# First head's operands of the prompt attention loaded during the new tokens' attention, and the state rows copied at that stage's start

**Profiler page.** How to read it: one execution, slowest core, us unless ns; L and a number is a source line. 1 busy time by engine, 2 the same in 40 slices (tenths; PEclk the granted TensorE clock), 3 DMA queues, 4 the chain that set the end, 5 groups by cost and what they waited for, 6 DMA issues and landing times. The chain is left out here.

```text
span 2574.8 us, 44989 instructions
## 1 busy us (share of the span) xinstructions
PE 2260.5 (88%) x13982; PEld 1844.6 (72%) x13982; DVE 1213.6 (47%) x1854; ACT 799.2 (31%) x1362; POOL 708.9 (28%) x771
## 2 busy tenths in 40 slices
PE   8999994798896729889898899697999999999998
PEld 2444442798883427666776677486999999999998
DVE  1778785333323226666666676663111111145554
ACT  2122221333320015554555555322111111133332
POOL 1999995565523311221122211000000000000000
PEclk9999996699997859998989998898999999999999
DMA  7688886644442494554455433322111111122210
GB/s 260 203 263 266 264 256 211 145 123 113 112 132 63 119 220 125 157 143 114 118 154 144 131 108 99 108 82 88 48 45 49 45 45 49 45 74 75 71 34 26
DMA packets 322993, 317.03 MB, mean 123 GB/s; under 512 B 133290, under 2 KB 230996, under 8 KB 322476
## 3 DMA queue, kind: packets, MB, share of 16 engines
q1 hardware_dynamic: 260108, 244.11, 32.2%
q0 software_dynamic: 18336, 43.32, 7.1%
q10 hardware_dynamic: 44368, 27.40, 3.7%
HBM read 283.00 MB, written 36.44 MB: 124 GB/s over the span
## 5 line engine op out<-in xcount | busy, mean ns | idle before, releaser
L234 POOL TENSOR_TENSOR key_products<-key_pages,sb_q_rows 128x512 f32<-128x512 f32 x256 | 342.2, 1376 | 78.0 <-DMA key_pages<-in_cache_sb_kv 57.0
L382 PE MATMUL pp<-w_in_sb,xT_sb 128*128 128x512 f32 (+3 forms) x864 | 354.3, 570 | 6.1 <-DMA w_in_sb<-in_w_in 6.1
L2089 PE MATMUL pg<-h_turned_hi,w_gu_hi 128*128 128x344 f32 x1056 | 338.1, 320 | 10.2 <-DVE h_turned_lo L2137 10.2
L2091 PE MATMUL pg<-h_turned_hi,w_gu_lo 128*128 128x344 f32 x1056 | 338.2, 320 | 0.0
L2090 PE MATMUL pg<-h_turned_lo,w_gu_hi 128*128 128x344 f32 x1056 | 337.9, 320 | 0.0
L382 PEld LDWEIGHTS pp<-w_in_sb,xT_sb 128*128 128x128 f32 (+1 forms) x864 | 156.1, 183 | 194.9 <-issue 187.7
L2200 POOL DMA_DIRECT2D out_y_prompt<-y_rows x32 | 17.5, 545 | 905.6 <-DVE y_rows L2258 905.6
L1021 POOL TENSOR_SCALAR late<-late 128x128 f32<-128x128 f32 (+3 forms) x64 | 105.2, 1644 | 552.1 <-DVE late L1283 552.1
L2132 DVE TENSOR_TENSOR w_gu_lo<-late,w_gu_hi 128x512 fp32r<-128x512 f32 x88 | 60.9, 692 | 402.2 <-ACT w_gu_hi L2102 402.2
L2218 PE MATMUL py<-w_down_hi,act_hi 128*128 128x256 f32 x704 | 202.4, 287 | 16.6 <-DVE w_down_lo L2275 16.6
L2089 PEld LDWEIGHTS pg<-h_turned_hi,w_gu_hi 128*128 128x128 f32 x1056 | 199.4, 189 | 10.7 <-issue 10.0
(11 more groups left out here) (295 smaller groups left out, 4730.3 us busy)
## 6 DMA issues: line engine op xcount, KB each, us to landing
key_pages<-in_cache_sb_kv SPq DMA_DIRECT2D x256, 256.0 KB, 3.1
late<-in_cache_sb_kv SPq DMA_DIRECT2D x256, 256.0 KB, 3.0
late<-in_w_gate_up SPq DMA_DIRECT2D x88, 256.0 KB, 2.9
late<-in_cache_nsa_kv POOLq DMA_DIRECT2D x256, 64.0 KB, 2.6
late<-in_cache_nsa_kv SPq DMA_DIRECT2D x256, 64.0 KB, 2.6
late<-in_w_down SPq DMA_DIRECT2D x4, 2816.0 KB, 10.9
w_in_sb<-in_w_in SPq DMA_DIRECT2D x5, 2048.0 KB, 17.2
scratch_T_hi<-turned_hi ACTq DMA_DIRECT2D x8, 896.0 KB
```

Of the source, the lines that this page charges most:

```text
L234: eng.tensor_tensor(prod[:, m % PR], kr[:, m % KR], qb[:, b % 2], ALU.mult).then_inc(multiplied, 1)
L382: mm = eng.matmul(pp[0:R, m % 4, 0:b - a], xT[:, u, k, 0:R], w[:, k, a:b], start=(k == 0), stop=(k == KT - 1))
L2089: eng.matmul(pg[:, e, c, 0:CW], w_hi[:, h, j, :], hT_hi[:, k, cols], start=k == 0, stop=False)
L2091: mm = eng.matmul(pg[:, e, c, 0:CW], w_lo[:, h, j, :], hT_hi[:, k, cols], start=False, stop=k == KT - 1)
```

**Old kernel.**

- Time, median of 3 runs: 2581.02 us (2566.75 to 2590.02)
- The profiled execution's own time: 2576.74 us
- Its span in the profile: 2574.8 us
- PE busy: 2260.5 us (88%)
- DVE busy: 1213.6 us (47%)
- ACT busy: 799.2 us (31%)
- POOL busy: 708.9 us (28%)
- DMA moved: 317.03 MB, mean 123 GB/s
- PE busy, 900 to 960 us: 13.6 us

**Reference program.**

```python
top_val, top_idx = lax.top_k(score, min(N_SEL, nb))      # blocks chosen per new token
ks = gather(kb, top_idx); vs = gather(vb, top_idx)       # their keys and values
...
win_all = jnp.concatenate([s_win, win_s], axis=1)        # state rows, one row shifted
...
z = jnp.einsum('bthd,bshd->bhts', q, k) * HEAD_DIM ** -0.5
mask = k_pos[None, :] < q_pos[:, None]
log_1m = jnp.where(mask, jax.nn.log_sigmoid(-z), 0.0)
suffix = lax.cumsum(log_1m, axis=3, reverse=True) - log_1m
a = jnp.where(mask, jnp.exp(jax.nn.log_sigmoid(z) + suffix), 0.0)
...
return (yp, ys, nsa_p, nsa_s, sb_p, sb_s, win_keep_p, win_all[:, dseq:])
```

**Patch.** The loads of the first head's rows (`head0`), of the selected and window keys (`keys0`) and of the new tokens' scores (`z_s`) are issued in `attend_new`, ahead of its gathers, into buffers that both stages share. The masks are loaded and converted in `compress`. The copy of the state rows moves from the end of the SyncE queue to the GpSimd queue ahead of its gathers. To make room, several tiles of `attend_new` become views of `late`. In `attend_prompt` the value rows `vx` move from the SyncE queue to the ScalarE queue, and the load of the second head waits for them.

```diff
@@ compress @@
+        g["early"] = ExitStack()
+        right = lambda n, s, t: g["early"].enter_context(nc.sbuf_tensor(n, s, t, side="right"))
+        g.update({"masks": right("masks_b", [P, 3, P], BF16), "cmask": right("cmask_b", [P, TILES, 64], BF16),
+                  "identb": right("ident_b", [P, P], BF16), "rowok": right("rowok", [P, 1], F32)})
...
             # gpsimd
                 load_pages(eng, "pool")
+                eng.tensor_copy(g["identb"][:, :], ident[:, :])
+                eng.wait_ge(masks_loaded, 32)
+                eng.tensor_copy(g["masks"][:, :, :], masksf)
+                eng.tensor_copy(g["cmask"][:, :, :], cmaskf)
...
             # sync
                 load_pages(eng, "sync")
+                eng.dma_start(masksf, io["c_masks"]).then_inc(masks_loaded, 16)
+                eng.dma_start(cmaskf, io["c_cmask"]).then_inc(masks_loaded, 16)
+                eng.dma_start(g["rowok"][:, :], io["c_rowok"]).then_inc(ready_for_decode, 16)
@@ attend_new @@
-        kT = sb("keys_turned", [P, 2, 1024])
+        kT = late[:, 4096:6144].rearrange("p (u n) -> p u n", u=2)
...
             # sync
                 for b in range(1, NB, 2):
                     forced(eng, b)
+                for i, t in enumerate((T_KS, T_KW)):
+                    eng.dma_start(keys0[0:HD, i].bitcast(F32), turned_rows["T_hi"][:, t:t + 2, :]).then_inc(keys0_loaded, 16)
+                    eng.dma_start(keys0[HD:P, i].bitcast(F32), turned_rows["T_lo"][:, t:t + 2, :]).then_inc(keys0_loaded, 16)
+                eng.wait_ge(o_done, 1)
+                eng.dma_start(late[:, 8192:10240], g["z_s"]).then_inc(z_loaded, 16)
                 eng.wait_ge(ids_set, 1)
                 gather(eng, 0, range(NB))
-                eng.dma_start(io["win_s_out"][:, 0:WINDOW - 1, :], io["state"][:, 1:WINDOW, :]).then_inc(outs_stored, 16)
-                eng.dma_start(io["win_s_out"][:, WINDOW - 1, :], io["win_new"]).then_inc(outs_stored, 16)
...
                 eng.wait_ge(outs_stored, 32)
+                eng.wait_ge(keys0_loaded, 64)
+                eng.wait_ge(z_loaded, 16)
+                eng.wait_ge(head0_loaded, 160)
             # gpsimd
                 for b in range(0, NB, 2):
                     forced(eng, b)
+                eng.dma_start(io["win_s_out"][:, 0:WINDOW - 1, :], io["state"][:, 1:WINDOW, :]).then_inc(outs_stored, 16)
+                eng.dma_start(io["win_s_out"][:, WINDOW - 1, :], io["win_new"]).then_inc(outs_stored, 16)
                 eng.wait_ge(ids_set, 1)
                 gather(eng, 1, range(NB))
             # scalar
+                for name, part, t in (("qs", "T_hi", T_QS), ("qs_lo", "T_lo", T_QS), ("qn", "T_hi", T_QN), ("qn_lo", "T_lo", T_QN)):
+                    for half in range(2):
+                        eng.dma_start(head0[name][HD * half:HD * half + HD, :].bitcast(F32), io[part][t * HD:t * HD + HD, :]).then_inc(head0_loaded, 16)
+                for half, part in enumerate(("T_hi", "T_lo")):
+                    eng.dma_start(head0["ks"][HD * half:HD * half + HD, :].bitcast(F32), io[part][T_KB * HD:T_KB * HD + HD, :]).then_inc(head0_loaded, 16)
                 eng.wait_ge(cmp_max, 1)
@@ attend_prompt @@
             # sync
-                for half in range(2):
-                    eng.dma_start(qs[HD * half:HD * half + HD, 0].bitcast(F32), q_rows).then_inc(first_loaded, 16)
-                eng.dma_start(masksf[:, :, :], io["c_masks"]).then_inc(masks_loaded, 16)
-                eng.dma_start(cmaskf[:, :, :], io["c_cmask"]).then_inc(masks_loaded, 16)
-                eng.dma_start(rowok[:, :], io["c_rowok"]).then_inc(masks_loaded, 16)
-                eng.dma_start(late[:, 8192:10240], g["z_s"]).then_inc(z_loaded, 16)
                 eng.dma_start(tri[:, :], io["c_tri"]).then_inc(dec_loaded, 16)
                 eng.dma_start(diag[:, :], io["c_diag"].rearrange("a h d -> a (h d)")).then_inc(dec_loaded, 16)
                 load_values(0, 0)
-                for j in range(2):
-                    eng.dma_start(vx[:, 0, :, j, 0:HD], io["nsa_p"]...).then_inc(vx_loaded, 16)
-                    eng.dma_start(vx[:, 1, :, j, 0:HD], io["win_p"]...).then_inc(vx_loaded, 16)
                 load_values(1, 1)
             # gpsimd
-                load_head(0, 0, slice(6, 10))
+                eng.wait_ge(vx_loaded, 64)
                 load_head(1, 1)
             # tensor
-                eng.wait_ge(consts_set, 1)
...
                     if zero(N) and m == 1:
                         eng.wait_ge(vx_loaded, 64)
+                        eng.wait_ge(ones_set, 1)
             # scalar
-                for dst, part, t in ((ks[0:HD], "T_hi", T_KB), (ks[HD:P], "T_lo", T_KB), (qs_lo[0:HD], "T_lo", T_QS), (qs_lo[HD:P], "T_lo", T_QS)):
-                    eng.dma_start(dst[:, 0].bitcast(F32), io[part][t * HD:t * HD + HD, :]).then_inc(first_loaded, 16)
-                for i, t in enumerate((T_KS, T_KW)):
-                    eng.dma_start(kT[0:HD, i].bitcast(F32), turned_rows["T_hi"][:, t:t + 2, :]).then_inc(keys_loaded, 16)
-                    eng.dma_start(kT[HD:P, i].bitcast(F32), turned_rows["T_lo"][:, t:t + 2, :]).then_inc(keys_loaded, 16)
+                for j in range(2):
+                    eng.dma_start(vx[:, 0, :, j, 0:HD], io["nsa_p"]...).then_inc(vx_loaded, 16)
+                    eng.dma_start(vx[:, 1, :, j, 0:HD], io["win_p"]...).then_inc(vx_loaded, 16)
                 eng.preload_act_table_set("natural_log_exp_and_others")
             # vector
-                eng.wait_ge(masks_loaded, 48)
-                eng.memset(vx[:, :, :, :, HD:HD + 1], 1.0)
-                eng.tensor_copy(identb[:, :], ident[:, :])
-                eng.tensor_copy(masks[:, :, :], masksf[:, :, :])
-                eng.tensor_copy(cmask[:, :, :], cmaskf[:, :, :]).then_inc(consts_set, 1)
-                eng.tensor_scalar(gates[:, 0, 0:24:3], gates[:, 0, 0:24:3], rowok[:, 0:1], None, ALU.mult)
+                eng.memset(ones[:, :], 1.0)
+                eng.memset(vx[:, :, :, :, HD:HD + 1], 1.0).then_inc(ones_set, 1)
```

More of the change, by code:

```diff
@@ L528, in compress @@
         kc, vc, wk, d = g["kc"], g["vc"], g["wk"], g["dec"]
-        ready_for_decode = sem("decode_tables_loaded")
+        masksf = g["late"][:, 10240:10624].rearrange("p (m j) -> p m j", m=3)
+        cmaskf = g["late"][:, 10624:11136].rearrange("p (t c) -> p t c", t=TILES)
+        ready_for_decode, masks_loaded = sem("decode_tables_loaded"), sem("masks_loaded")
         def load_quarter(eng, who, b, h):
@@ L606, in _ @@
                     eng.dma_start(wk[:, b], io["state"][b].rearrange("(t p) e -> p t e", p=P)).then_inc(ready_for_decode, 16)
-                eng.wait_ge(ready_for_decode, 16 * 19)
+                eng.wait_ge(ready_for_decode, 16 * 20)
             @block.tensor
@@ L847, in attend_prompt @@
         RING, COLS4 = 8, 4
-        kT = sb("kT_sel_win", [P, 2, KVH, SEQ], F32R)
+        kT = g["keys0"]
         vx = sb("v_sel_win", [P, 2, TILES, KVH, HD + 1])
[L852 to L856, removed]
-        vs = sb("v_sb", [P, 2, TILES, HD])
[L858 to L863, removed]
+        pair = lambda n: (g["head0"][n], sb(n + "_head1", [P, SEQ], F32R))
+        qn, qs, qn_lo, qs_lo, ks = map(pair, ("qn", "qs", "qn_lo", "qs_lo", "ks"))
+        vs = sb("v_sb", [P, 2, TILES, HD])
+        masks, cmask, identb = (g[k] for k in ("masks", "cmask", "identb"))
         nm = sb("minus_max", [P, 64])
@@ L892, in attend_prompt @@
         orow = sb("o_row", [1, 512])
-        masks_loaded, vx_loaded, dec_loaded, consts_set, pool_steps = map(sem, ("masks_loaded", "vx_loaded", "dec_consts_loaded", "consts_set", "pool_steps"))
+        vx_loaded, dec_loaded, ones_set, pool_steps = map(sem, ("vx_loaded", "dec_consts_loaded", "ones_set", "pool_steps"))
         sb_loaded = [sem("sb_head_loaded0"), sem("sb_head_loaded1")]
@@ L896, in attend_prompt @@
         values_loaded = [sem("values_loaded0"), sem("values_loaded1")]
-        keys_loaded = sem("sel_win_keys_loaded")
-        first_loaded = sem("first_sb_head_loaded")
         names = ("qk_done", "max_done_a", "z_copied", "log_done", "relu_done", "scan_done", "logw_ready", "exp_done", "stick_done",
@@ L903, in attend_prompt @@
         v_loaded = [sem(f"v_loaded{r}") for r in range(RING)]
-        z_loaded = sem("z_loaded")
         names = ("logged", "softplus_done", "cum_done", "logw_done", "weights_done",
@@ L950, in load_values @@
                     eng.dma_start(vs[:, u], v.rearrange("p t o d -> p t (o d)")).then_inc(values_loaded[u], 16)
-                q_rows = io["T_hi"][T_QS * HD:T_QS * HD + HD, :]
-                for half in range(2):
-                    eng.dma_start(qs[HD * half:HD * half + HD, 0].bitcast(F32), q_rows).then_inc(first_loaded, 16)
-                eng.dma_start(masksf[:, :, :], io["c_masks"]).then_inc(masks_loaded, 16)
-                eng.dma_start(cmaskf[:, :, :], io["c_cmask"]).then_inc(masks_loaded, 16)
```

(58 more changed lines are left out.)

**Outcome.** Change in run time: -0.75%.

The kernel after takes 2560.99 us (median of 20 runs, 2552.5 to 2574.36); before, 20 runs gave 2579.97 us (2566.75 to 2592.59). The ratio is 0.9925, 95% interval 0.9908 to 0.9941: about 19 us or 0.75% faster. The profiled span fell from 2574.8 to 2554.9 us.

The account below looks back on a forecast made before the run. The prediction took transfers, not arithmetic, to set the pace at the seam between the new tokens' and the prompt's attention. It summed 2581 - 32 (seam gain) + 2 (early transfers' cost) to about 2550 us, range 2533 to 2573.

Parts of the forecast that it names:

- The gain at the seam: Between new tokens' and prompt's attention: scores need no load, value rows land near 922 instead of 954.6 us; about 32 us saved.
- The state copy gave nothing directly: End of the first stage: moving the state copy gains nothing directly, because the last result, not the copy, ends that stage.
- the cost of the early transfers: New tokens' attention: 9.7 MB go ahead of the gathers, 39 us of transfers, yet the stage ends within 2 us of before.
- the gathers are limited by issue, so the late start should be caught up: New tokens' attention: 72 gathers on one queue take 78 us to issue, so starting late should add at most 2 us.
- some 20 us of them: Start of the gathers, 804.67 us: of 39 us of moved transfers at 251 GB/s, some 20 come after it.
- The other side: New tokens' attention: gathers queue behind all moved transfers, issue stalls, the stage ends 39 us later, the gain is lost: 2588 us.

**Why the prediction was right in sign and too large in size.**

I forecast 2550 us, 31 us less than before, and 2560.99 us came, 19 us less than the 2579.97 us of before in the same series. That is inside the range of 2533 to 2573, but 12 us of the gain didn't come: it is 0.75%, where I had given 0.58 to more than 1% and 0.36 to within 1%.

**The gain at the seam was right.** The seam is where the prompt's attention follows the new tokens' attention. I expected the scores to wait for no load and the value rows to land about 14 us after the seam, 32 us saved. Measured from the first issue of the prompt's attention to the first product with the value rows, 46.7 us became 12.7: 33.9 us saved. TensorE's wait of 29.7 us for the masks became one of 5.2 us that ends at the seam, and its wait of 12.1 us for the selected keys is gone (2.5 us for VectorE stand there now). These 33.9 us are the main cause of the speedup, and with the state copy put back behind the gathers they show nearly undiminished: 2556.06 us against 2588.22, ratio 0.9876, 32 us less.

**The state copy gave nothing directly, as I said.** With it alone moved ahead of the gathers, the new tokens' stage changed by 0.5 us (130.56 to 131.02). The kernel's ratio was 0.9971 (0.9942 to 0.9999), so a small gain that the stage doesn't show isn't excluded.

**The step that failed is the cost of the early transfers.** I put it at 2 us, by the step "the gathers are limited by issue, so the late start should be caught up". It cost 12.7: the stage grew from 130.6 to 143.2 us, 12.0 of it because the 72 gathers of the SyncE queue were issued in 90.10 us instead of 78.09. The inference is backwards. A chain that issues without a pause, one gather every 1.08 us, has no slack in which to catch up; only transfers that land late, but were issued on time, could be caught up. In each kernel measured, the next stage's first issue followed the last of these gathers by 24.6 to 27.8 us, so what their issue loses the stage loses. And issue did stall: single gathers on that queue, 0.60 us each before, took up to 4.27 us from 808 to 831 us, while the moved transfers were still running. The trace of before held a warning that I didn't read: after the seam, with the DMA engines as busy as they get there (share 1.21), one load on the SyncE queue took 28.30 us to issue.

**What sets the 12 us** is that moved transfers were still in flight when the gathers began. I had worked out that some 20 us of them would be, and that the gathers would not mind. By the packets in the trace it was 25.5 us: the gathers began at 808.4 us and the last load ended at 833.9. The state copy alone ahead of the gathers left them at 78.05 us, and the loads alone at 78.70: the first ended 3.9 us after the first gather's issue, the second 0.4 us after it. Both together gave 90.10. The same state copy, put at the moment the gathers start and with no loads moved, made them 87.48 us, with one issue of 7.87 us; it ended 22.1 us after the first gather, so sharing the engines is enough. With the keys and scores moved to GpSimd's queue the figure was 83.51, and the last load ended 22.6 us after the first gather: 6.6 of the 12 us went with the queue that the loads stand on, and 5.4 us remained, each by one profile.

With half of the state copy put back behind the gathers, these took 86.19 us. The copy's bytes were halved, but it ran for 19.8 us instead of 21.2, and the last load ended 21.4 us after the first gather instead of 25.5. So the delay follows the time for which moved transfers are in flight beside the gathers more closely than their bytes; it was 0.24 to 0.47 us for each such microsecond in the four slowed kernels, and what sets that figure stays open.

The copy may win over the gathers by the size of its packets. From 800 to 808 us in the kernel after, the GpSimd queue moved 1.57 MB in 24 packets, some 65 KB each, while the gathers' packets on the SyncE queue carry about 230 bytes (0.14 MB in 600). Beside the copy alone, the gathers' landing rate on the other queues fell from 0.30 to 0.14 MB in 10 us. The Trainium skill ("DMA: Bandwidth & Descriptors", section "Queues, rings and completion order") says that each DMA engine goes round its queues packet by packet; the two packet sizes and the two rates fit that, but no row shows the turns (in those 10 us the three queues moved 200, 600 and 600 packets). No run here changed the packet size alone, so this part is argued and not shown. The same page (section "Issuing engines are not separate DMA queues") says that transfers started by different engines share the same DMA engines; the trace agrees, with 87.48 us of SyncE gathers beside a copy on GpSimd's queue.

**The other side did not come.** I named an ending of 2588 us, with the new tokens' stage 39 us longer. It was 12.7 us longer: the transfers used the idle time ahead of the gathers (0.91 of the engines from 780 to 820 us, against 0.25 before), and only the rest of them met the gathers.

**What to carry to other kernels.**

Before moving loads ahead of a chain of small gathers, work out when the DMA engines will have finished them, and move no more than they finish by the first gather; here 5.6 MB or 4.1 MB, done at most 3.9 us after it, cost the gathers under 1 us, and 9.7 MB, done 25.5 us after it, cost 12. Reckon in time and not in bytes over a peak rate: half of the copy took 19.8 us where the whole took 21.2. A chain that is limited by issue has the least slack of all, so a stall in it goes straight to the stage's end. A large copy that nobody waits for belongs where no small transfers are being issued: with the copy put back behind the gathers the new tokens' stage took 133.5 us instead of 143.2, and the ratio to before was 0.9876 instead of 0.9925. The two ratios come from different series, and the times themselves, 2556.06 and 2560.99 us, are only 5 us apart.

**What was not expected of the hardware.**

An issue on the SyncE queue is not a fixed price: a gather's took 0.60 us in the kernel before, and 4.27 or 7.87 us while other transfers ran, with no releaser named in the profile. The kernel before has a longer one still, for a load of the value rows right after the seam, where a load of the same size took 1.11 us later on:

```profile
913.48 28.30 SPq L963 DMA_DIRECT2D v_sel_win<-out_nsa_p  x1
...
948.29 1.11 SPq L963 DMA_DIRECT2D v_sel_win<-out_nsa_p  x1
```

GpSimd's issues of gathers didn't lengthen from 808 to 831 us in the kernel after, as its timeline shows:

```profile
820.88 0.58 POOL L1433 DMA_DIRECT2D kv_sel<-in_cache_nsa_kv  x1 [0.33 <-issue]
```

So the queues behave differently under the same load: the gathers on GpSimd kept their pitch of 0.91 us, those on SyncE and ScalarE did not (ScalarE's first 16 took 22.82 us instead of 17.21).

A small new wait appeared after the seam. GpSimd loads the second head only when the value rows have landed, and its first step on the first head's scores then waits behind ten issues, 933.99 to 939.14 us; TensorE waits 4.05 us for the weights that hang on it:

```profile
941.13 0.47 PE L1070 MATMUL turned_ps<-ident,stick_weights 128*128 128x128 f32 x1 [4.05 <-ACT stick_weights L1183]
```
